# A two-layer decoder trunk on one core: transpose, router and last norm taken up by token half, the norm's scale and shift folded into the router's weights, the position bias read unreversed

## The chip, the core and the metric

The kernel runs on one core of a Trainium2 chip, as one program written engine by engine: TensorE (PE in the profile), VectorE (DVE), ScalarE (ACT), GpSimd (POOL) and SyncE (SP), each with its own list of instructions, tied together by counted semaphores. The metric is the device time of one execution in microseconds.

## The reference

256 tokens of 1024 values pass through two layers. Each layer has a mixer and a hierarchical mixture of experts, and each of the four results is added to the stream and normalised:

```python
for i in range(2):
    mix = mamba2_mixer(h, ...)        if i == 0 else dilated_attention(h, q_w, k_sh, v_sh, o_w, rel_bias)
    h = layer_norm(DN_ALPHA * h + mix, ln_g[i, 0], ln_b[i, 0])     # (x - mean) * rstd * g + b
    ffn = hier_moe(h, ...)
    h = layer_norm(DN_ALPHA * h + ffn, ln_g[i, 1], ln_b[i, 1])

def hier_moe(h, group_w, group_b, expert_w, expert_b, gate_w, up_w, down_w):
    g_logits = t @ group_w + group_b                    # 4 groups, the best one is taken
    e_logits = einsum('nd,gde->nge', t, expert_w) + expert_b     # 8 experts a group, the best two
    # hid = silu(t @ gate_w[e]) * (t @ up_w[e]); out += gate * (hid @ down_w[e]), for the chosen e
```

The mamba mixer (layer 0) ends with `y @ out_w` (2048 rows), the attention (layer 1) with `o @ o_w` (1024 rows). The attention adds to every logit a bias that depends on the head and on the distance between the two tokens alone (`rel_bias[bucket(distance)]`), and drops forbidden distances. Everything is float32.

## The kernel before

**Tiling.** The 256 tokens are two tiles of 128 (`t` = 0, 1, the token halves); 1024 values are eight blocks of 128 (`KD`). `h` holds the stream with tokens on partitions, `hT` the same with values on partitions, as the matmuls need it. A result for one token half is two PSUM banks of 128x512 (`c` = 0, 1, the column halves).

**Weights.** SP loads all big weights in 2 MB slabs into a ring of six slots (`ring`). A slot is loaded when the semaphore `w_used` says that its slab before was consumed; the order on SP is that of use: the in-projection, z and out-projection slabs, the experts of layer 0, k, q, v and o weights, the experts of layer 1. For the dense layers a weight is split into a high and a low part, so that three fast matmuls give float32 accuracy: ACT writes the high part into the next slot (`high_chunk`, L367), POOL or DVE the low one (`low_chunk`, L374), quarter by quarter.

**A layer's experts** (`experts`, `expert_pair`). Router logits come from `hT` by 16 matmuls (L661). A chain of small DVE steps (L1407 to L1478) finds the groups, the experts and each token's rank. Tokens are then gathered per expert by a matmul with a 0/1 matrix (L590), and the experts are done two at a time: gate (first calls of L600), up (later calls of L600), down (L637), and a matmul that puts the result back on the tokens (L650, L651, `COMBINE`), added by DVE (L1376). The first pair's experts are guessed from the router's biases, so that its six slabs can be loaded ahead; every later pair's slabs are asked for only when the routing is known and the slot is free. A pair is 12 MB of weights.

**Norms** (`layer_norm` on DVE, n = 0 to 3). DVE adds the mixer's banks to the stream (L1297), takes statistics (L1298 to L1300), POOL raises to the power -0.5 (L874), DVE normalises (L1288). PE transposes the normalised tile (`normed`, L578), ACT and DVE bring it to `hT` with scale and shift applied per partition (`copy_hT`, L1024, L1317), and POOL applies scale and shift to `h` itself (L892, L894). After the last norm DVE does that for the first half (L1309, L1310) and POOL for the second. `keep_clock` (L569) are matmuls whose result nobody reads.

**What sets the order around the change.** Each engine's list is written out by hand. On PE the out-projection (`out_block`, L547) takes row blocks 0 to 11 for both halves, then 12 to 15 for half 0 and then for half 1, and signals DVE once a half (`mix_mm`, L562). The o-projection (L804) is alike.

**The bias.** PE multiplies a one-hot table by `rel_bias` (L447), DVE adds the forbidden distances (L1166), and POOL writes the result, one row of 384 a head, to memory (`toeplitz_rows`, L831). Later POOL reads it back so that partition p starts p values further on (L881); that gives the rows in reversed order. After the experts of layer 0 PE turns them by eight matmuls with a reversed unit matrix (L717), and ACT copies the result (L1085).

## Time and profile before

| | us |
|---|---|
| median of three runs | 1325.91 |
| lowest, highest | 1323.99, 1326.39 |
| the profiled execution | 1322.74 |
| its span, first to last instruction | 1320.9 |

| engine | busy us | share of the span |
|---|---|---|
| PE, matmuls | 1248.8 | 95% |
| PE, weight loads | 751.5 | 57% |
| DVE | 458.3 | 35% |
| ACT | 326.6 | 25% |
| POOL | 230.6 | 17% |

The core moved 422.09 MB, 320 GB/s over the span. The page's 40 slices show two long stretches at 429 GB/s, one for each layer's experts, and a mean granted TensorE clock of 0.977 of full speed. The span is read in stages: the in-projection to about 104 us, the state-space part to 207, the out-projection to 254, the routing to 284, the experts of layer 0 to 747, the attention to 901, the routing of layer 1 to 930, its experts to 1305, and the end.

### The profile page before, as it was taken

How to read it: one execution, taken by the hardware profiler on the slowest of the kernel's cores; microseconds unless marked ns; L12 is line 12 of the kernel's file. 1: busy time of each engine (PE TensorE's matmuls, PEld its weight loads, DVE VectorE, ACT ScalarE, POOL GpSimd, SP SyncE). 2: the span in 40 equal slices, each digit the busy share in tenths (PEclk: the TensorE clock that was granted, in tenths of full speed). 3: DMA queues.
4: the chain of work that ended last, by engine and by line, in shares of the span. 5: the costliest groups of instructions: out<-in, count | busy, mean ns of one | idle time of the engine just before them, and what ended most of it. 6: DMA issues, size and time to landing. Idle time of an engine off the chain costs nothing.

```text
span 1320.9 us, 17126 instructions
## 1 busy us (share of the span) xinstructions
PE 1248.8 (95%) x6624; PEld 751.5 (57%) x6624; DVE 458.3 (35%) x978; ACT 326.6 (25%) x529; POOL 230.6 (17%) x116
## 2 busy tenths in 40 slices
PE   6898989999999999999999899998999999999994
PEld 6897777655444454544444387866544554444452
DVE  3753674532222222222222324454222222222224
ACT  4674446111111111111111355440211111111100
POOL 1364558210000000000000386413000000000002
PEclk9998999989999999999999999998999999999997
DMA  9331115949999999999999633056699999999991
GB/s 362 157 121 64 65 64 193 357 170 429 428 429 429 429 429 429 428 429 429 429 429 429 284 125 131 26 209 276 248 429 429 429 429 428 428 429 429 429 428 73
DMA packets 32948, 422.09 MB, mean 320 GB/s; under 512 B 3424, under 2 KB 5616, under 8 KB 7824
## 3 DMA queue, kind: packets, MB, share of 16 engines
q1 hardware_dynamic: 30736, 414.04, 75.1%
q10 hardware_dynamic: 1616, 5.43, 1.2%
q0 software_dynamic: 560, 2.12, 0.5%
q8 instruction: 24, 0.39, 0.1%
q14 instruction: 12, 0.10, 0.0%
HBM read 420.51 MB, written 1.07 MB: 319 GB/s over the span
## 4 chain that ended last, share of the span: by engine, by line
PE 43%; issue 39%; DVE 6%; POOL 4%; PEld 3%; ACT 2%; DMA 1%; PEldq 1%; POOLq 0%; DVEq 0%; SPq 0%; ACTq 0%
PE bank L600 15%; PE bank L637 7%; PE bank L590 4%; PE bank L420 4%; PE bank L741 4%; POOL split_ring L374 3%; PEld bank L547 2%; PE bank L739 2%; DVE arena L1244 1%; PEld bank L804 1%; PE bank L650 1%; PE bank L661 1%; DMA ring<-in_in_w 1%; PE bank L651 1%; DVE arena L1210 1%
## 5 line engine op out<-in xcount | busy, mean ns | idle before, releaser
L600 PE MATMUL bank<-ring,arena 128*64 128x512 f32 x1856 | 442.2, 594 | 0.0
L600 PEld LDWEIGHTS bank<-ring,arena 128*64 128x64 f32 x1856 | 169.3, 137 | 252.5 <-issue 225.0
L374 POOL TENSOR_TENSOR split_ring<-ring,split_ring 128x1024 fp32r<-128x1024 f32 x56 | 142.5, 2576 | 540.4 <-ACT split_ring L367 540.4
L637 PE MATMUL bank<-ring,arena 128*64 128x512 f32 x928 | 206.3, 595 | 1.7 <-DVE arena L1363 1.7
L637 PEld LDWEIGHTS bank<-ring,arena 128*64 128x64 f32 x928 | 65.6, 137 | 120.6 <-issue 116.9
L1376 DVE TENSOR_TENSOR arena<-arena,bank 128x512 f32<-128x512 f32 x116 | 71.9, 682 | 162.4 <-PE bank L651 162.4
L590 PE MATMUL bank<-arena 128*128 128x128 f32 x928 | 116.7, 280 | 2.8 <-DVE arena L1439 2.8
L590 PEld LDWEIGHTS bank<-arena 128*128 128x128 f32 x928 | 109.7, 194 | 2.9 <-issue 2.9
L1371 DVE SCALAR_TENSOR_TENSOR split_arena<-bank,arena,split_arena 128x512 fp32r<-128x512 f32 x58 | 40.9, 747 | 174.4 <-ACT split_arena L1048 174.4
L1048 ACT ACTIVATE split_arena<-bank,arena 128x512 fp32r<-128x512 f32 x58 | 36.7, 683 | 251.2 <-PE bank L637 251.2
L1359 DVE TENSOR_TENSOR arena<-arena,bank 128x512 f32<-128x512 f32 x29 | 20.0, 690 | 197.1 <-PE bank L600 197.1
L874 POOL TENSOR_TENSOR arena<-arena 128x1 f32<-128x1 f32 x8 | 5.2, 658 | 456.2 <-DVE arena L1300 456.2
L420 PE MATMUL bank<-split_arena 128*128 128x256 f32 x552 | 73.6, 292 | 3.6 <-DVE arena L1210 2.4
L1040 ACT ACT_TABLE_LOAD x27 | 34.6, 1283 | 169.5 <-PE bank L600 169.5
L420 PEld LDWEIGHTS bank<-split_arena 128*128 128x128 f32 x552 | 70.3, 198 | 5.0 <-DVE arena L1210 2.6
L1043 ACT ACTIVATE split_arena<-bank 128x256 fp32r<-128x256 f32 x29 | 11.1, 383 | 247.7 <-DVE arena L1361 247.7
L367 ACT ACTIVATE split_ring<-ring 128x1024 fp32r<-128x1024 f32 x64 | 63.2, 1048 | 10.5 <-issue 6.4
L741 PE MATMUL bank<-split_arena,split_ring 128*128 128x256 f32 x384 | 50.8, 292 | 3.9 <-ACT split_arena L1028 2.6
L650 PE MATMUL bank<-split_arena 128*128 128x512 f32 x116 | 48.3, 416 | 3.3 <-DVE split_arena L1371 3.3
L741 PEld LDWEIGHTS bank<-split_arena,split_ring 128*128 128x128 f32 x384 | 48.6, 197 | 4.7 <-issue 3.4
L495 PE MATMUL bank<-split_ring,split_arena 128*128 128x512 f32 x192 | 46.4, 400 | 2.9 <-issue 2.8
L547 PE MATMUL bank<-split_ring,split_arena 128*128 128x512 f32 x192 | 45.6, 395 | 1.4 <-DVE split_arena L1233 1.0
(259 smaller groups left out, 1227.5 us busy)
## 6 DMA issues: line engine op xcount, KB each, us to landing
ring<-in_gate_w SPq DMA_DIRECT2D x58, 2048.0 KB, 18.0
ring<-in_up_w SPq DMA_DIRECT2D x58, 2048.0 KB, 18.1
ring<-in_down_w SPq DMA_DIRECT2D x58, 2048.0 KB, 15.3
ring<-in_in_w SPq DMA_DIRECT2D x9, 2048.0 KB, 15.6
ring<-in_out_w SPq DMA_DIRECT2D x4, 2048.0 KB, 8.6
ring<-in_kv_w SPq DMA_DIRECT2D x4, 2048.0 KB, 8.1
ring<-in_q_w SPq DMA_DIRECT2D x2, 2048.0 KB, 10.5
ring<-in_o_w SPq DMA_DIRECT2D x2, 2048.0 KB, 7.8
```

The lines of the kernel that those rows point to most:

```text
L367: nc.scalar.activation(split_ring[:, (j + 1) % RING, c * CH:(c + 1) * CH], ring[:, j % RING, c * CH:(c + 1) * CH], ACT.Copy).then_inc(w_fu ...
L374: unit.tensor_tensor(split_ring[:, j % RING, here], ring[:, j % RING, here], split_ring[:, (j + 1) % RING, here], ALU.subtract).then_inc(d ...
L420: last = mm(bank[i % 2][:, 0:S], w[:, k, :], a[:, k, :], start=n == 0 and k == 0, stop=n == 2 and k == KD - 1)
L495: mm(bank[2 + t][:, :], a[:, k, t * P:(t + 1) * P], w[:, k, :], start=k == 0 and n == 0, stop=k == KD - 1 and n == 2)
L547: mm(bank[4 + 2 * t + c][:, :], a[:, i, t * P:(t + 1) * P], w[:, i % 4, c * 512:(c + 1) * 512], start=i == 0 and n == 0, stop=i == 15 and ...
L590: last = mm(bank[half][:, k * P:(k + 1) * P], h[:, t, d:d + P], sel[:, t, :], start=t == 0, stop=t == TB - 1)
L600: last = mm(bank[out_bank][64 * e:64 * e + 64, :], exT[:, k, 64 * e:64 * e + 64], wide(base + first + e)[:, k, :], start=k == 0, stop=k == ...
L637: last = mm(bank[5 + c][64 * e:64 * e + 64, :], hidT[:, k, 64 * e:64 * e + 64], tall(base + 4 + e)[:, k, c * 512:(c + 1) * 512], start=k = ...
L650: mm(bank[b][:, :], selT[:, t * P:(t + 1) * P], y_high[:, cc], start=True, stop=False)
L741: last = mm(bank[u % 2][:, 0:S], w[:, k, (n % 4) * P:(n % 4 + 1) * P], a[:, k, :], **ends)
L1371: V.scalar_tensor_tensor(y_low[:, cc], bank[5 + c][:, :], slot_gate[:, 0:1], y_high[:, cc], ALU.mult, ALU.subtract).then_inc(m["y_low"], 1)
L1376: V.tensor_tensor(a, a, bank[b][:, :], ALU.add).then_inc(m["added"], 1)
```

## The change

- **Out-projection and o-projection.** Row blocks 8 to 11 are done for token half 0, then 12 to 15 for half 0, one column half after the other; then 8 to 11 for half 1, the transposes of half 0's normalised tile, 12 to 15 for half 1's column half 0, the router logits of half 0, and 12 to 15 for column half 1. `mix_mm` is signalled per column half, by the last matmul instead of by a drain. The o-projection signals per column half too; its transposes and logits follow half by half. The spare matmuls ahead of the second transpose are gone.
- **Router.** `hT` is a plain copy of the transposed normalised tile. The scale is multiplied into the router's weights once (DVE, in the in-projection stage), and shift times weights, a sum over 1024 rows, is made by 16 matmuls and added to the router's bias (`folded`). The logits are 40 wide: four padding columns with a bias of -3.0e38 take the place of a fill and a copy.
- **Place of the second gather.** The second half of the first gather is behind the small matmul for the expert list.
- **Last pair of a layer.** Down is done for column half 0, then 1; in the last pair the put-back of half 0 stands amid half 1. DVE takes the statistics between the additions. At the end of layer 0's experts, ACT's first two high quarters of the k weights stand between the two high parts of the result, and POOL's fourth low quarter behind the norm.
- **Last norm.** Four fused DVE instructions, (x - mean) * scale and * rstd + shift for each half, in place of six steps on DVE and POOL.
- **Bias.** The scratch is written 128 times a head, (16, 128, 384), by the same POOL instruction, and read with a stride of 383, which gives the rows in the right order; the read stands after the low quarters of out-projection row blocks 4 to 7. Eight matmuls and eight ACT copies are gone.

In the diff, a line of "..." marks what is left out.

```diff
-        toeplitz_rows = nc.dram_tensor("toeplitz_rows", (AH, 384), F32).ap()
+        toeplitz_rows = nc.dram_tensor("toeplitz_rows", (AH, P, 384), F32).ap()
+        folded = take(2 * RC)
...
                     last.then_inc(dt_mm, 1)
+                    for L in range(2):
+                        for k in range(KD):
+                            c, b = C_RW + (L * KD + k) * RC, C_LNB + 2 * L * KD + k
+                            mm(bank[7][:, 400 + L * RC:400 + (L + 1) * RC], cst[:, b:b + 1].to_broadcast([P, P]),
+                               cst[:, c:c + RC], start=k == 0, stop=k == KD - 1)
...
+            for i in range(8, 12):
+                out_block(i, (0,))
             pe.wait_ge(yT_rest, 16)
+            def last_blocks(t):
+                for c in range(2):
+                    for i in range(12, 16):
+                        last = out_block(i, (t,), (c,))
+                    last.then_inc(mix_mm, 1)
+                    if t and c == 0:
+                        router_logits(0, 0)
...
+            last_blocks(0)
+            for i in range(8, 12):
+                last = out_block(i, (1,))
+            last.then_inc(w_used, 2)
+            turn_normed(0, 0)
+            last_blocks(1)
...
-                keep_clock(idle[t], 4 - t_bank(n - 1))
...
-                for k in range(4):
-                    for c in range(2):
+                for c in range(2):
+                    for k in range(4):
...
+                        if c and k == 1 and not following:
+                            combine(0)
+                    if c == 0:
+                        last.then_inc(m["down_first"], 1)
...
-                mm(bank[i % 2][:, :], cst[:, C_REV:C_REV + P], bias[:, 2 * i:2 * i + 2, :], start=True,
-                   stop=True).then_inc(att["rev"], 1)
...
-            normed(3, (0, 3))
+            turn_normed(1, 0)
+            router_logits(1, 0)
+            turn_normed(1, 1)
+            router_logits(1, 1)
...
-                    pool.dma_start(toeplitz_rows, trow[:, :]).then_inc(tb_out, 16)
+                    pool.dma_start(toeplitz_rows, trow.unsqueeze(1).to_broadcast([AH, P, 384])).then_inc(tb_out, 16)
...
+                if i == 1:
+                    pool.wait_ge(tb_out, 16)
+                    pool.wait_ge(y_ready, G)
+                    skewed = bass.AP(tensor=toeplitz_rows.tensor, offset=toeplitz_rows.offset + P - 1,
+                                     ap=[[383, P], [P * 384, AH], [1, S]])
+                    pool.dma_start(bias[:, :, :], skewed).then_inc(tb_in, 16)
...
                 for c in range(2):
+                    if c == 1 and split_next:
+                        for chunk in (0, 1):
+                            high_chunk(act, J_ATT, chunk, q + 1)
...
-            high_chunks(4)
-            for i in range(8):
-                act.wait_ge(att["rev"], i + 1)
-                A(bias[:, 2 * i:2 * i + 2, :], bank[i % 2][:, :].rearrange("p (h c) -> p h c", h=2),
-                  ACT.Copy).then_inc(att["bias"], 1)
...
+                    V.tensor_tensor(w, w, gain.unsqueeze(2).to_broadcast([P, KD, RC]), ALU.mult)
+                V.tensor_tensor(folded[:, :], bank[7][:, 400:400 + 2 * RC], row[:, R_RB:R_RB + 2 * RC], ALU.add)
...
+            def last_norm():
+                for t in range(TB):
+                    link(V.scalar_tensor_tensor(h[:, t, :], yacc[:, t, :], lnst[:, 24 + 2 * t:25 + 2 * t],
+                                                lnw[:, 0, :], ALU.subtract, ALU.mult))
+                    dve.wait_ge(rstd_ready, G + TB * 3 + t + 1)
+                    V.scalar_tensor_tensor(h[:, t, :], h[:, t, :], lnst[:, 28 + t:29 + t], lnw[:, 1, :],
+                                           ALU.mult, ALU.add).then_inc(h_final[t], 1)
...
+                rest(0)
+                add(0)
+                add(1)
+                dve.wait_ge(m["added"], q * 4 + 3)
+                column_sums(lnst, yacc, 0, 0)
+                rest(1)
+                column_sums(lnst, yacc, 1, 0)
+                for t in range(TB):
+                    add(2 + t)
+                    dve.wait_ge(m["added"], q * 4 + (4 + t))
+                    column_sums(lnst, yacc, t, 1)
+                    variance(lnst, t)
...
-                link(V.tensor_copy(gpad[:, :, 0:4], lg[:, :, 0:4]))
```

PE, from the out-projection to the routing of layer 0, before (L547 out-projection, L480 transposes of the last y group, L578 transposes of the normalised tile, L569 spare matmuls, L661 router logits):

```order
L547 MATMUL bank<-split_ring,split_arena 128x512 x96
L480 MATMUL bank<-arena 128x128 x8
L547 MATMUL bank<-split_ring,split_arena 128x512 x96
L578 MATMUL bank<-arena 128x128 x8
L569 MATMUL bank<-arena 128x512 x3
L578 MATMUL bank<-arena 128x128 x8
L661 MATMUL bank<-arena 128x36 x16
L569 MATMUL bank<-arena 128x512 x3
```

The same place now (L557 out-projection, L490 the y transposes, L599 transposes of the normalised tile, L590 router logits, L615 spare matmuls):

```order
L557 MATMUL bank<-split_ring,split_arena 128x512 x96
L490 MATMUL bank<-arena 128x128 x8
L557 MATMUL bank<-split_ring,split_arena 128x512 x72
L599 MATMUL bank<-arena 128x128 x8
L557 MATMUL bank<-split_ring,split_arena 128x512 x12
L590 MATMUL bank<-arena 128x40 x8
L557 MATMUL bank<-split_ring,split_arena 128x512 x12
L599 MATMUL bank<-arena 128x128 x8
L590 MATMUL bank<-arena 128x40 x8
L615 MATMUL bank<-arena 128x512 x3
```

The transposes and logits of half 0 stand amid the out-projection's last 24 matmuls; behind the out-projection only half 1's are left, and only one block of spare matmuls.

PE, the last expert pair of a layer, before (L637 down, L650 and L651 the put-back, ISA and REGISTER_ALU the program's own semaphore waits):

```order
L637 MATMUL bank<-ring,arena 64x512 x16
L647 ISA
L650 MATMUL bank<-split_arena 128x512
L651 MATMUL bank<-split_arena 128x512
L650 MATMUL bank<-split_arena 128x512
L651 MATMUL bank<-split_arena 128x512
L647 REGISTER_ALU
L650 MATMUL bank<-split_arena 128x512
L651 MATMUL bank<-split_arena 128x512
L650 MATMUL bank<-split_arena 128x512
L651 MATMUL bank<-split_arena 128x512
```

The same place now (L692 down, L683 and L684 the put-back):

```order
L692 MATMUL bank<-ring,arena 64x512 x12
L679 ISA
L683 MATMUL bank<-split_arena 128x512
L684 MATMUL bank<-split_arena 128x512
L683 MATMUL bank<-split_arena 128x512
L684 MATMUL bank<-split_arena 128x512
L692 MATMUL bank<-ring,arena 64x512 x4
L679 REGISTER_ALU
L683 MATMUL bank<-split_arena 128x512
L684 MATMUL bank<-split_arena 128x512
L683 MATMUL bank<-split_arena 128x512
L684 MATMUL bank<-split_arena 128x512
```

The first four put-back matmuls moved ahead of the last quarter of down.

DVE, from the last addition of layer 1's last pair to the end, before (L1376 addition, L1298 to L1300 statistics, L1288 normalise, L1309 and L1310 scale and shift of half 0):

```order
L1376 TENSOR_TENSOR arena<-arena,bank 128x512
L1486 REGISTER_ALU
L1298 BN_STATS arena<-arena 128x6 x2
L1299 BN_AGGR arena<-arena 128x2
L1300 TENSOR_SCALAR arena<-arena 128x1
L1298 BN_STATS arena<-arena 128x6 x2
L1299 BN_AGGR arena<-arena 128x2
L1300 TENSOR_SCALAR arena<-arena 128x1
L1288 TENSOR_SCALAR arena<-arena 128x1024 x2
L1309 TENSOR_TENSOR arena<-arena 128x1024
L1310 TENSOR_TENSOR arena<-arena 128x1024
```

The same end now, from the third addition's statistics on (L1446 the fourth addition, L1340 to L1345 statistics, L1370 and L1373 the fused last norm):

```order
L1340 BN_STATS arena<-arena 128x6
L1344 BN_AGGR arena<-arena 128x2
L1345 TENSOR_SCALAR arena<-arena 128x1
L1446 TENSOR_TENSOR arena<-arena,bank 128x512
L1464 REGISTER_ALU
L1340 BN_STATS arena<-arena 128x6
L1344 BN_AGGR arena<-arena 128x2
L1345 TENSOR_SCALAR arena<-arena 128x1
L1370 SCALAR_TENSOR_TENSOR arena<-arena 128x1024
L1373 SCALAR_TENSOR_TENSOR arena<-arena 128x1024
L1370 SCALAR_TENSOR_TENSOR arena<-arena 128x1024
L1373 SCALAR_TENSOR_TENSOR arena<-arena 128x1024
```

The statistics of half 0 moved ahead of the last addition, and of half 1 only one column half is left behind it; two multiply-add pairs of 1024 columns close the list, one pair for each token half, and POOL's two instructions of 1024 columns are gone.

## Rows read from the trace of the kernel before

**Rows 1.** Windows: busy us (instructions) by engine, PEclk, DMA share, GB/s.

```profile
298.00:500.00 202.00, 202.00 (x1041) 100.08 (x1040) 51.30 (x93) 29.28 (x43) 0.00 (x0) 1.00 1.01 429
```

**Rows 2.** Timeline, start and length in us: SP's first load behind the first pair.

```profile
291.43 0.94 SPq L319 DMA_DIRECT2D ring<-in_gate_w  x2
```

**Rows 3.** Timeline of PE, in-projection stage, the matmuls of the same kind.

```profile
19.41 3.65 PE L442 MATMUL bank<-arena 128*128 128x32 f32 x32
```

**Rows 4.** The bias scratch: transfers (KB, us to landing), timeline, chain of waits.

```profile
arena<-toeplitz_rows POOLq DMA_DIRECT2D x1, 2048.0 KB, 15.9
toeplitz_rows<-arena POOLq DMA_DIRECT2D x1, 24.0 KB, 3.0
...
47.95 0.69 POOL L831 DMA_DIRECT2D toeplitz_rows<-arena  x1
...
114.42 4.24 DVE arena L1244 x16
```

**Rows 5.** Timeline, out-projection to the gather of layer 0.

```profile
242.36 11.69 PE L547 MATMUL bank<-split_ring,split_arena 128*128 128x512 f32 x48 [0.23 <-issue]
...
258.08 0.81 DVE L1288 TENSOR_SCALAR arena<-arena 128x1024 f32<-128x1024 f32 x1 [0.67 <-POOL arena L874]
...
261.69 5.90 PE L661 MATMUL bank<-arena 128*128 128x36 f32 x32 [1.65 <-DVE arena L1317]
...
267.40 5.47 PE L569 MATMUL bank<-arena 128*128 128x512 f32 x6
...
267.90 1.83 DVE L1410 COPY arena<-arena 128x8 f32<-128x8 f32 x1
...
273.91 0.41 PE L669 MATMUL bank<-arena 128*128 128x32 f32 x2 [1.04 <-DVE arena L1432]
...
276.41 5.44 PE L590 MATMUL bank<-arena 128*128 128x128 f32 x32 [1.39 <-DVE arena L1439]
```

**Rows 6.** Timeline, the same stretch of layer 1.

```profile
895.37 5.79 PE L804 MATMUL bank<-split_ring,split_arena 128*128 128x512 f32 x24 [0.23 <-issue]
...
908.79 7.01 PE L661 MATMUL bank<-arena 128*128 128x36 f32 x32 [1.65 <-DVE arena L1317]
...
914.44 2.35 POOL L894 TENSOR_TENSOR arena<-arena 128x1024 f32<-128x1024 f32 x1
...
916.11 0.71 DVE L1410 COPY arena<-arena 128x8 f32<-128x8 f32 x1
...
923.49 3.81 PE L590 MATMUL bank<-arena 128*128 128x128 f32 x32 [1.38 <-DVE arena L1439]
```

**Rows 7.** Windows of 2 us, columns as in rows 1; PEclk is third from the right.

```profile
264.00:266.00 2.00, 2.00 (x11) 2.00 (x11) 0.00 (x0) 0.00 (x0) 2.00 (x2) 0.50 1.05 436
908.00:910.00 2.00, 1.21 (x6) 1.24 (x7) 0.73 (x4) 0.46 (x2) 1.92 (x2) 0.51 1.00 426
```

**Rows 8.** Timeline, last pair of layer 0 to the first attention projection.

```profile
735.39 7.48 PE L637 MATMUL bank<-ring,arena 128*64 128x512 f32 x32 [0.86 <-DVE arena L1363]
...
745.20 9.33 POOL L374 TENSOR_TENSOR split_ring<-ring,split_ring 128x1024 fp32r<-128x1024 f32 x4 [475.50 <-ACT split_ring L367]
...
747.81 7.42 PE L717 MATMUL bank<-arena 128*128 128x512 f32 x16 [1.20 <-DVE arena L1376]
...
755.07 1.70 DVE L1288 TENSOR_SCALAR arena<-arena 128x1024 f32<-128x1024 f32 x2 [3.66 <-POOL arena L874]
...
761.20 12.82 PE L741 MATMUL bank<-split_arena,split_ring 128*128 128x256 f32 x92 [1.10 <-ACT split_arena L1028]
```

**Rows 9.** Timeline, last pair of layer 1 to the end.

```profile
1293.30 7.43 PE L637 MATMUL bank<-ring,arena 128*64 128x512 f32 x32 [0.88 <-DVE arena L1363]
...
1305.64 1.43 DVE L1298 BATCH_NORM_STATS2 arena<-arena 128x6 f32<-128x512 f32 x2
...
1307.42 1.41 DVE L1298 BATCH_NORM_STATS2 arena<-arena 128x6 f32<-128x512 f32 x2
...
1311.15 1.22 DVE L1309 TENSOR_TENSOR arena<-arena 128x1024 f32<-128x1024 f32 x1
...
1314.65 3.20 POOL L894 TENSOR_TENSOR arena<-arena 128x1024 f32<-128x1024 f32 x1
```

347 lines of the change are left out of this document (183 added, 164 removed).

## The prediction

> **What bounds the kernel now.** I read the windows of the stages first, then the timelines of the seams between them. In the experts' stage the core moves 429 GB/s with the DMA engines fully busy, while PE is busy too [rows 1]; a pair's 12 MB (12.6 million bytes) are 29.3 us at that rate. So that stage is as long as its loads, and neither a faster put-back nor a faster addition inside it is worth anything. But its stream of loads has a start: SP asks for the second pair's slabs only when the first pair's gate matmuls have freed their slots [rows 2], and those stand behind the routing. A microsecond saved between a mixer's last matmul and the gather therefore moves the whole stream by a microsecond, in both layers. The other places where nothing streams are the in-projection, the seam from layer 0's experts to the attention, and the end. The change touches all of them, and the sum is made seam by seam.
>
> **In-projection (slower).** Sixteen matmuls of 128x40 are added. The sixteen of 128x32 beside them took 3.65 us [rows 3]; by call that is 3.65, by column 4.56 at most, and I take 3.7, since the two sizes are near. I count it whole: PE is the engine that the convolution's pipeline follows here. DVE gets two multiplies of 128x320 and a small addition. A two-input instruction of 1024 columns took 1.22 [rows 9], so these are about 0.4, 0.4 and 0.2: 1.0 us, between 0 (if DVE waits anyway) and 2. Term: +4.7, between +3.6 and +6.6.
>
> **The scratch (no cost).** It is written 128 times: 3.15 MB in place of 24 KB. The issue ends at 48.6, and the first instruction of DVE that needs the space starts at 114.4, which leaves 65.8 us (the added 4.7 moves both). Bounds from rows 4: at the rate of the 2048 KB read, 15.9 us while other loads ran, it is 24 us; scaled from the small write, 128 x 3.0, it is 384. The 3.0 us is a small transfer's and I go by the read: hidden, at 0. POOL's issue grows toward a microsecond or so and lies in POOL's idle time. The read-back moves from 258 to about 225 and may slow the last out-projection slab a little; I take 0, at most 1.
>
> These 16 source rows are the place where a rule speaks against the change. The Trainium skill, SBUF — State Buffer, "Door 1: The DMA port swizzle", says that a transfer is only as fast as the ports that its partitions reach, 27.2 GB/s each; 16 neighbouring partitions reach four. An estimate by that page is 29 us, still less than half the time there is, so the sum would be the same and only the rival of a late scratch a little likelier than by the read alone. The trace of before has no large transfer from few rows, and no run so far shows it.
>
> **Layer 0, out-projection to gather.** Before: last matmul at 254.05 (242.36 + 11.69), second half normalised at 258.89, so a norm of 4.8; logits from 261.69 to 267.59, gather at 276.41 [rows 5]. Now the last matmul comes later by the transposes and logits of half 0 that stand ahead of it: eight transposes at about 1.1 (the gather's 32 passes of the same size took 3.81 [rows 6], 0.12 each, and the last one has to run out) and eight logits at 0.23 each [rows 3], 1.8. That is 257.0. Of the norm, one column half is done beforehand, an addition and a statistics pass of 0.7 each [rows 9], so 3.4 are left: 260.4. Transposes 1.1, a copy of 128x512 at 0.7: 262.2. Eight logits take 1.8 at the full clock and 3.5 at half (16 took 7.01 in layer 1, all at the lower level [rows 6, 7]): 264.0 to 265.7. The copy that vanishes was 1.83 [rows 5], so that from the end of the logits to the gather 8.82 become 7.0: 271.0 at best. But three spare matmuls stand behind the logits, 5.47 at half clock [rows 5], and from the mask on to the gather it is 2.5 (273.91 to 276.41): 265.7 + 5.5 + 2.5 = 273.7. The trace shows PE at half its clock here, 0.50 in the window from 264 on (1.2 of 2.4 GHz), after it waited for the norm and 1.65 us for the copies [rows 5, 7]; the wait for the norm is longer now. So I take nearly the slow figure: -3.0, between -2.4 and -5.4. Slots for up and down are freed up to 6 us later, 26 us before their use: no cost.
>
> **Layer 1, o-projection to gather.** No matmul is added ahead of the end at 901.16 [rows 6]. Half 0 is transposed and its logits are done by 904.7, while DVE does the second norm: 901.16 + 3.4 = 904.6. Transposes 905.7, copy 906.4, eight logits 908.2 (full) or 909.9 (half), against 915.80; 0.71 more for the copy that goes [rows 6]. That is -8.3 or -6.6. At half clock the spare matmuls take another 1. And POOL is now in the way: scale and shift of `h` start at 902.3, and four passes of 2.35 [rows 6] last until 911.9. The row to read is the vanishing copy: 1.83 us in layer 0, where POOL's last pass ended with it, but 0.71 in layer 1 [rows 5, 6], for 8 columns. Small DVE steps can be held by a POOL pass, here up to 2.3 us. I take -6.3, between -4.5 and -8.3.
>
> The Trainium skill, SBUF — State Buffer, "Who interferes with whom", says that a VectorE instruction with two inputs in SBUF waits while GpSimd reads SBUF. By that rule removing the copy moves the wait to the next subtraction, and of the copy's 1.83 us nothing would come back where POOL still runs. In layer 0 POOL is done before the routing starts and the term stays; in layer 1 the term would be -6.0, and without any such wait -8.3. The 1.83 agrees with the rule.
>
> **Layer 0's experts to the attention.** Before: down ends at 742.87, POOL's four low quarters last to 754.53 and hold the power step, the second normalise ends at 756.77; the bias matmuls lie beside that and end at 755.23 [rows 8]. Now: four put-back matmuls inside down add 1.0, so 743.9. Then high part 0.7, low part 0.75, two matmuls 0.5, addition 0.7, statistics 0.7, two small steps 0.4 (1307.07 to 1307.42 [rows 9]), and for half 1 addition, statistics, small steps 1.8, with 0.4 of hops: 749.9. POOL's three quarters, from about 741.6, end near 749. Power and two normalises end at 751.9: 4.9 earlier. What is late next is the clock. PE was kept busy by the 7.4 us of bias matmuls; now it waits some 5 us, and after such waits it ran at half [rows 7]. A slower stretch of three more microseconds costs 1.5: -3.4, between -1 and -5.
>
> **The end.** Before, POOL's last pass ends at 1317.85 [rows 9]. Now: down ends at 1300.73 + 1.0, the same 6.0 to DVE's last statistics give 1307.8, and four fused passes at 1.22 [rows 9] end at 1312.7: -5.1, between -4 and -6.
>
> **Sum.** 4.7 - 3.0 - 6.3 - 3.4 - 5.1 = -13.1. The profiled execution of 1322.74 (span 1320.9 and 1.8 around it) becomes 1309.6. The median before, 1325.91, is 3.2 above it, and the forecast for the median is 1325.9 - 13.1 = 1312.8.
>
> **Rivals.**
> - *The clock and POOL take most of it back* (0.12). For it: both layers' seams run at half clock already [rows 7], and three seams now have a longer wait for PE. Against it: more of PE's work lies within the seams. All slow ends: +6.6 - 2.4 - 4.5 - 1 - 4 = -5.3, so 1320.6.
> - *The earlier start is not returned by the loads* (0.06): the experts' stream would be held by something later than the first gate. Then only in-projection, seam and end count: 4.7 - 3.4 - 5.1 = -3.8, so 1322.1. For it: PE ran at its own pace for some pairs before the loads caught up. Against it: the loads themselves already follow each other without a gap from the first gate on [rows 1, 2].
> - *The scratch is not written in time* (0.04), slower. DVE would wait at 114 us. It decides when the write takes over 65.8 us, or is slower than 48 GB/s, and the kernel is slower than before from 65.8 + 13.1 = 79 us, 40 GB/s. At the small write's rate (24 KB in 3.0 [rows 4]) it would be 384 us, so 318 more and about 1631. Against it: the 3.0 us hold nearly no data.
> - *It does what it says* (0.78): 1312.8, its own range 1306 to 1319.
>
> **The numbers.** Terms added at their ends give -22 to -5; they will hardly all fall to one side, so I give 1304.5 to 1321. 0.2%, 2.7 us, is what a measurement can tell. Faster: 0.78, 0.12 and most of the second, 0.93; the same 0.03; slower 0.04.
>
> **What would show it.** Right: the first DVE pass of the state-space part as late as before plus 4 to 5 us and with no wait for the scratch; the gather of layer 0 near 278 (with the +4.7) and its distance from the out-projection's end shorter; of layer 1, mixer's end to gather 16 us in place of 22; last normalise of layer 0 nine us behind down in place of 14; last down to the end some 15 us. Wrong: a wait on POOL's transfer before 120 us, a gap in the loads behind the first gate, or half clock through the first attention projections for more than 6 us.

## The result

The kernel before took 1326.15 us in the median of 18 executions (1322.28 to 1330.25), the changed one 1321.64 of 18 (1315.79 to 1325.44), taken side by side. The ratio is 0.9967 [0.9955, 0.9979], which is 4.4 us: faster by more than the 0.2% that can be told from no change, but a third of the 13.1 us forecast, and 0.6 us above the range given. A second comparison of the same two kernels gave 0.9977 [0.9961, 0.9992]. The profiled execution took 1321.35 us (span 1319.5, clock 0.969); the one before 1322.74 (span 1320.9, clock 0.977).

Single traces differ by some us, so each kernel was traced twice. The table gives the length of each stage in both traces, the difference of the means, and the forecast.

| stage | before | changed | difference | forecast |
|---|---|---|---|---|
| start to the first z tile | 103.6, 106.6 | 110.4, 112.1 | +6.1 | +4.7 |
| to the out-projection | 103.5, 102.7 | 103.1, 103.3 | +0.1 | 0 |
| to the gather of layer 0 | 69.3, 69.3 | 68.4, 68.4 | -0.9 | -3.0 |
| to the gate | 7.8, 7.6 | 7.6, 6.2 | -0.8 | 0 |
| to layer 0's last down | 451.2, 450.8 | 451.0, 451.1 | 0 | 0 |
| to the first scores | 51.0, 51.1 | 49.6, 49.9 | -1.3 | -3.4 |
| to the o-projection | 91.6, 91.6 | 93.2, 93.2 | +1.6 | 0 |
| to the gather of layer 1 | 45.5, 45.5 | 41.0, 41.0 | -4.5 | -6.3 |
| to the gate | 6.1, 6.1 | 9.0, 7.5 | +2.1 | 0 |
| to layer 1's last down | 363.7, 364.0 | 363.5, 363.3 | -0.5 | 0 |
| to the end | 27.6, 27.6 | 22.9, 23.0 | -4.7 | -5.1 |
| sum | 1321.9 | 1319.2 | -2.8 | -13.1 |

The two experts' stages kept their length: the loads did hand every microsecond on. The gain was lost in the stages where nothing streams. Seven readings of the trace after say how; line numbers are those of the changed kernel.

First the in-projection, the timeline of PE, DVE and POOL (start, length, engine, line, operation, count, and in brackets the idle time ahead and what ended it); [rows 3] answer to its first line.

```profile
19.47 3.65 PE L447 MATMUL bank<-arena 128*128 128x32 f32 x32
22.96 4.79 PE L453 MATMUL bank<-arena 128*128 128x40 f32 x32
27.67 1.46 PE L457 MATMUL bank<-arena 32*16 32x384 f32 x2
...
51.37 1.94 DVE L1246 SCALAR_TENSOR_TENSOR arena<-arena 128x1 f32<-128x1 f32 x1
...
51.29 2.00 POOL L297 TENSOR_TENSOR split_arena<-ring,split_arena 128x1024 fp32r<-128x1024 f32 x1 [2.13 <-ACT split_arena L960]
...
55.04 4.56 PE L425 MATMUL bank<-split_arena 128*128 128x256 f32 x24 [1.44 <-issue]
```

The sixteen new matmuls (32 passes of PE) took 4.79 us, not 3.7. A DVE step on one column took 1.94 us where its neighbours take 0.16: it began 0.08 after a POOL pass and ended at 53.31, with that pass (53.29). The next convolution and so the next channel tile of PE were late by that.

The clock in the same place, windows of 2 us (columns as in rows 1):

```profile
23.00:25.00 2.00, 2.00 (x21) 2.00 (x20) 0.34 (x1) 0.00 (x0) 0.00 (x0) 1.00 1.00 426
25.00:27.00 2.00, 2.00 (x14) 2.00 (x13) 0.00 (x0) 0.00 (x0) 0.00 (x0) 0.61 0.99 418
27.00:29.00 2.00, 2.00 (x6) 0.72 (x5) 0.00 (x0) 0.00 (x0) 0.00 (x0) 0.50 0.99 418
```

At 1.00 PE did 21 passes of this size in 2 us, at 0.61 only 14. The clock fell to 1.2 GHz amid the small matmuls and stayed there into the tile behind them. The kernel before had such a stretch too: its windows show 0.50 from 24 to 26 us and 0.65 from 26 to 28, in the channel tile behind its own small matmuls.

Then layer 0's seam; [rows 5] answer to it.

```profile
260.86 3.02 PE L557 MATMUL bank<-split_ring,split_arena 128*128 128x512 f32 x12
269.39 1.97 PE L599 MATMUL bank<-arena 128*128 128x128 f32 x8 [5.50 <-DVE arena L1350]
271.19 3.64 PE L590 MATMUL bank<-arena 128*128 128x40 f32 x16
281.81 3.47 PE L632 MATMUL bank<-arena 128*128 128x128 f32 x16 [1.39 <-DVE arena L1523]
...
266.51 2.82 DVE L1350 TENSOR_SCALAR arena<-arena 128x1024 f32<-128x1024 f32 x1 [0.67 <-POOL arena L921]
276.10 0.19 DVE L1499 TENSOR_TENSOR arena<-arena 128x8 f32<-128x8 f32 x1
...
266.44 2.33 POOL L933 TENSOR_TENSOR arena<-arena 128x1024 f32<-128x1024 f32 x1
...
273.92 2.34 POOL L935 TENSOR_TENSOR arena<-arena 128x1024 f32<-128x1024 f32 x1
```

The normalise of half 1 took 2.82 us in place of 0.81. POOL had begun to scale half 0 of `h` 0.07 us before it. In POOL's list both power steps stand ahead of the four passes, so the first pass starts at the very moment at which DVE wants to normalise. PE then waited 5.50 us and did transposes and logits at half its clock.

Layer 1 shows the same; [rows 6] answer to it.

```profile
908.83 2.83 DVE L1350 TENSOR_SCALAR arena<-arena 128x1024 f32<-128x1024 f32 x1 [0.66 <-POOL arena L921]
917.97 0.65 DVE L1499 TENSOR_TENSOR arena<-arena 128x8 f32<-128x8 f32 x1
...
916.25 2.35 POOL L935 TENSOR_TENSOR arena<-arena 128x1024 f32<-128x1024 f32 x1
...
924.13 3.75 PE L632 MATMUL bank<-arena 128*128 128x128 f32 x16 [1.38 <-DVE arena L1523]
927.97 2.98 PE L632 MATMUL bank<-arena 128*128 128x128 f32 x16
```

The small subtraction ended with POOL's last pass (918.62 and 918.60). Behind it the gather ran at 0.50 in the windows from 924 on, where it had the full clock before, and PE was busy with it for 6.7 us in place of 3.8 (5.4 in the second trace).

The seam to the attention; [rows 8] answer to it.

```profile
756.04 3.53 PE L623 MATMUL bank<-arena 128*128 128x128 f32 x16 [4.05 <-DVE arena L1350]
766.37 11.27 PE L777 MATMUL bank<-split_arena,split_ring 128*128 128x256 f32 x80 [1.36 <-DVE split_arena L1397]
...
761.65 4.67 DVE L1397 TENSOR_TENSOR split_arena<-arena,split_arena 128x512 fp32r<-128x512 f32 x4
...
763.25 19.38 POOL L375 TENSOR_TENSOR split_ring<-ring,split_ring 128x1024 fp32r<-128x1024 f32 x8 [3.50 <-ACT split_ring L368]
```

And the view of line L1397 by itself (shortest, median and longest in ns):

```profile
L1397 DVE TENSOR_TENSOR split_arena<-arena,split_arena x4: 684/684/2867, 761.6 to 763.5; 128x512 fp32r<-128x512 f32 x4
```

Down to last normalise is 16.9 us (740.39 to 757.24) where it was 21.4, so the path that the prediction followed did shrink by 4.5. But PE had nothing to do for 4.05 us, its transposes took 3.53 in place of 1.98, and the four subtractions on DVE took 4.67 in place of 2.49: the fourth began at 763.5, just behind a POOL pass that began at 763.25, and took 2.87 in place of 0.68. PE waited for it. Later, at the end of the attention, the half clock lasted from 872 to 879 where it had lasted from 870 to 874.

The end, DVE's timeline; it takes the place of the last two of [rows 9]:

```profile
1311.34 1.28 DVE L1370 SCALAR_TENSOR_TENSOR arena<-arena 128x1024 f32<-128x1024 f32 x1
...
1315.18 1.28 DVE L1373 SCALAR_TENSOR_TENSOR arena<-arena 128x1024 f32<-128x1024 f32 x1
```

Four passes, and the last ends at 1316.46 where POOL's had ended at 1317.85, although down began 3.3 us later.

Last the write of the bias table: the list of transfers (KB each, us from issue to landing), and a window.

```profile
toeplitz_rows<-arena POOLq DMA_DIRECT2D x1, 3072.0 KB, 37.2
...
arena<-toeplitz_rows POOLq DMA_DIRECT2D x1, 2048.0 KB, 9.6
```

```profile
60.00:70.00 10.00, 10.00 (x88) 10.00 (x88) 7.29 (x15) 5.74 (x10) 3.99 (x2) 1.00 0.97 96
```

37.2 us between 53 and 91, of the 66 there were; no wait of DVE for it. In [rows 4] the small write took 3.0 and the read 15.9. The DMA engines were busy for 97% of the time and moved 96 GB/s.

### The profile page after: what moved, and what is told of

It reads as the page before. It is cut to its first block, busy times and chain, and to the rows that moved or that the text cites. A ratio compares the mean times of both kernels' runs of the same rounds, so it can differ in the third digit from the quotient of the medians.

```text
span 1319.5 us, 17121 instructions
## 1 busy us (share of the span) xinstructions
PE 1248.2 (95%) x6628; PEld 756.9 (57%) x6628; DVE 465.4 (35%) x971; ACT 324.6 (25%) x519; POOL 225.7 (17%) x114
## 4 chain that ended last, share of the span: by engine, by line
PE 83%; DVE 6%; issue 4%; POOL 3%; ACT 2%; DMA 1%; SPq 0%; ACTq 0%; DVEq 0%; POOLq 0%
PE bank L642 33%; PE bank L692 16%; PE bank L632 8%; PE bank L425 5%; PE bank L777 3%; POOL split_ring L375 3%; PE bank L683 2%; PE bank L557 2%; PE bank L684 2%; PE bank L775 2%; PE bank L840 1%; DVE arena L1303 1%; PE bank L669 1%; DMA ring<-in_in_w 1%; PE bank L661 1%
## 5 line engine op out<-in xcount | busy, mean ns | idle before, releaser
L692 PE MATMUL bank<-ring,arena 128*64 128x512 f32 x928 | 206.7, 596 | 1.7 <-DVE arena L1430 1.7
L1446 DVE TENSOR_TENSOR arena<-arena,bank 128x512 f32<-128x512 f32 x116 | 72.2, 681 | 182.0 <-PE bank L684 182.0
L692 PEld LDWEIGHTS bank<-ring,arena 128*64 128x64 f32 x928 | 65.0, 137 | 120.6 <-issue 117.0
L632 PE MATMUL bank<-arena 128*128 128x128 f32 x928 | 119.7, 283 | 2.8 <-DVE arena L1523 2.8
L1100 ACT ACTIVATE split_arena<-bank,arena 128x512 fp32r<-128x512 f32 x58 | 39.9, 687 | 231.2 <-PE bank L692 231.2
L1089 ACT ACTIVATE split_arena<-bank 128x256 fp32r<-128x256 f32 x29 | 11.1, 383 | 247.5 <-DVE arena L1428 247.5
L777 PEld LDWEIGHTS bank<-split_arena,split_ring 128*128 128x128 f32 x384 | 49.3, 199 | 5.9 <-POOL split_ring L375 2.5
L683 PE MATMUL bank<-split_arena 128*128 128x512 f32 x116 | 48.5, 418 | 3.4 <-DVE split_arena L1439 3.4
L505 PE MATMUL bank<-split_ring,split_arena 128*128 128x512 f32 x192 | 45.7, 397 | 2.9 <-issue 2.8
L1269 DVE SCALAR_TENSOR_TENSOR arena<-bank,arena 128x255 f32<-128x255 f32 (+2 forms) x72 | 34.8, 483 | 38.7 <-ACT arena L975 36.9
```

The source lines that it names most:

```text
L505: mm(bank[2 + t][:, :], a[:, k, t * P:(t + 1) * P], w[:, k, :], start=k == 0 and n == 0, stop=k == KD - 1 and n == 2)
L632: last = mm(bank[half][:, k * P:(k + 1) * P], h[:, t, d:d + P], sel[:, t, :], start=t == 0, stop=t == TB - 1)
L683: mm(bank[b][:, :], selT[:, t * P:(t + 1) * P], y_high[:, cc], start=True, stop=False)
L692: last = mm(bank[5 + c][64 * e:64 * e + 64, :], hidT[:, k, 64 * e:64 * e + 64], tall(base + 4 + e)[:, k, c * 512:(c + 1) * 512], start=k = ...
L777: last = mm(bank[u % 2][:, 0:S], w[:, k, (n % 4) * P:(n % 4 + 1) * P], a[:, k, :], **ends)
L1100: A(y_high[:, c * 512:(c + 1) * 512], bank[5 + c][:, :], ACT.Copy, scale=slot_gate[:, 0:1]).then_inc(m["y_high"], 1)
```

## The experiments

All ran beside the kernel before; the ratios are to it, and the number in brackets behind a median is that of the executions. Kernels are the changed one with one edit, where nothing else is said; the edits are shown in short form.

### Controls

> The changed kernel once more, beside the other kernels of this call. In four traces the same in-projection took different times (z tile at 110.4, 111.9, 113.6 and 111.8 us), by where its stretch at half clock lay. Theory A (the in-projection varies from run to run): z tile between 110 and 114, the seams to within 0.1 us of the first trace (mixer's end to gather 17.9 in both layers), ratio to the kernel before 0.995 to 0.999. Rival B (the trace read first was the rule and the other kernels are slower there for a reason of their own): z tile at 110.4 again, ratio 0.9967.

Measured: 1321.32 us (12 executions), ratio 0.9977. z tile at 112.1, mixer's end to gather 17.95 and 17.93 (17.93 and 17.92 in the first trace). Theory A. In eight traces of kernels with the new matmuls the z tile started at 110.4 to 113.6, and the matmuls took 4.8 to 7.0 us, by when the clock fell.

> The kernel before once more, for a second trace of its in-projection. Theory A (the first trace showed a short half-clock stretch there by luck: 24.0 to 27.4 us, and the executions' median lies 1.5 to 3.4 us above the profiled one): z tile later than 103.6, at 104 to 107, the rest of the kernel's stages to within 1 us. Rival B (it is always 103.6, and the spread lies elsewhere): z tile at 103.6. Ratio 1.000.

Measured: ratio 1.0 [0.9982, 1.0018]; z tile at 106.6. Theory A. The half clock was longer (22 to 30 us), and this time a DVE step met a POOL pass in the kernel before as well:

```profile
47.49 2.03 DVE L1189 CAST first<-arena 128x2 int32<-128x2 f32 x1
...
47.48 2.02 POOL L296 TENSOR_TENSOR split_arena<-ring,split_arena 128x1024 fp32r<-128x1024 f32 x1 [2.17 <-ACT split_arena L919]
```

### POOL's order

```diff
+ if n == 0 and t == 0:      # layer 0: half 0's scale and shift ahead of half 1's power
+     scale_shift(0)
+ if n == 2:                 # layer 1: all four passes behind half 1's normalise
+     pool.wait_ge(xn_ready, TB * n + 2)
```

> The changed kernel, with POOL's scale and shift of h in another place of its queue: in layer 0 half 0's two passes stand ahead of half 1's power step, in layer 1 all four stand behind the normalise of half 1. Theory A (a POOL pass holds DVE's normalise of half 1, which took 2.82 us in place of 0.81 in both layers): the normalise takes 0.8 in both layers and begins 0.65 behind the small step on the variance; gate matmuls of both layers start about 2 us earlier each, and the kernel is some 4 us faster than the changed kernel, near 1317.6. Rival B (the long normalise is the clock's or the trace's and not POOL's): it stays at 2.8, time as the changed kernel, 1321.6. Rival C (held later instead): the normalise is short, but the small steps of the routing or h itself wait for POOL, which now ends later in layer 1; then 2 us at most, 1319.6.

Measured: 1319.26 us (11), ratio 0.9969 [0.9955, 0.9982]. The trace (timeline of DVE and POOL in layer 1, after DVE's normalise in layer 0):

```profile
267.55 0.81 DVE L1358 TENSOR_SCALAR arena<-arena 128x1024 f32<-128x1024 f32 x1 [0.68 <-POOL arena L927]
...
907.47 0.81 DVE L1358 TENSOR_SCALAR arena<-arena 128x1024 f32<-128x1024 f32 x1 [0.66 <-POOL arena L927]
...
913.28 2.19 DVE L1509 TENSOR_TENSOR arena<-arena 128x8 f32<-128x8 f32 x1
917.02 0.93 DVE L1518 TENSOR_TENSOR arena<-arena 128x2 f32<-128x2 f32 x1
...
915.53 2.41 POOL L922 TENSOR_TENSOR arena<-arena 128x1024 f32<-128x1024 f32 x1
```

Both normalises are short: B is out, the hold was POOL's. Mixer's end to gather became 15.4 in layer 0 (17.9 without the edit). In layer 1 it became 17.3 only: two small steps were now held, 2.0 and 0.8 us, the last until POOL's last pass ended, which is rival C there. From z tile to end the trace has 1204.6 us, where the changed kernel's two have 1209.1 and 1206.8. The median does not show this gain: the ratio lies within the two of the changed kernel.

### Spare matmuls where PE waits

```diff
+ keep_clock(5, 4)      # ahead of turn_normed(0, 1)
+ keep_clock(2, 1)      # ahead of turn_normed(1, 1)
+ keep_clock(4, 2)      # behind layer 0's last put-back, ahead of normed()
```

> The changed kernel, with spare matmuls of 128x512 where PE waits: five ahead of the transposes of half 1 in layer 0 (it waited 5.5 us there), two in layer 1 (2.1 us), four behind the last put-back of layer 0 (4.0 us). Theory A (the wait is what brings half the clock): granted clock 1.0 through the transposes and logits behind them; transposes of 16 passes 1.1 in place of 2.0, logits 1.9 in place of 3.6, first attention projection without a half-clock stretch: 2.5 us in layer 0, 1.8 to 4 in layer 1, 3 in front of the attention, together 6 to 9, near 1314. Rival B (the clock falls for the small matmuls of the transposes and logits too, whatever stands ahead): the windows still show 0.5 within 3 us behind the wait, and at most 2 us come back, 1320 or more. Rival C: the spare matmuls are late themselves, up to +1.

Measured: 1323.63 us (12), ratio 0.999 [0.9973, 1.0007]: no gain at all, rather a loss. The timeline of layer 0's seam:

```profile
272.20 1.09 PE L599 MATMUL bank<-arena 128*128 128x128 f32 x8 [0.85 <-DVE arena L1353]
273.55 2.32 PE L590 MATMUL bank<-arena 128*128 128x40 f32 x16 [0.25 <-ACT arena L1065]
...
277.14 1.97 DVE L1502 TENSOR_TENSOR arena<-arena 128x8 f32<-128x8 f32 x1
...
276.74 2.34 POOL L938 TENSOR_TENSOR arena<-arena 128x1024 f32<-128x1024 f32 x1
```

The clock was kept: transposes 1.09 in place of 1.97, logits 2.32 in place of 3.64. All that DVE had of it was given back at the next small subtraction, which took 1.97 in place of 0.19, held until POOL's last pass ended (279.11 and 279.08). Mixer's end to gather stayed at 17.9 in layer 0 and 18.0 in layer 1. So POOL's four passes, tied to the second power step, set the length of the seam; with a slower PE they only coincide with it.

In front of the attention the expectation missed as well. PE's timeline there:

```profile
759.13 1.09 PE L624 MATMUL bank<-arena 128*128 128x128 f32 x8 [0.62 <-DVE arena L1353]
...
769.12 11.36 PE L779 MATMUL bank<-split_arena,split_ring 128*128 128x256 f32 x80 [2.66 <-DVE split_arena L1400]
```

The windows show the full clock from 752 to 770, but the four subtractions on DVE still took 4.66, PE now waited 2.66 us for them (1.36 and 1.92 in the changed kernel's traces), and last down to first scores became 49.3 us in place of 49.6 and 49.9. So the clock by itself gives back 0.3 to 0.5 us in that seam, and not the 3 expected: with the clock kept, PE waits for the subtraction beside the POOL pass. No run takes that meeting away, so what it costs by itself is not shown.

Scores to o-projection took 91.5 in place of 93.2, as in all six traces with spare matmuls (91.3 to 91.6). That they are the reason is not shown: the changed kernel with the quarter write below has none and took 91.5 as well, and the kernel before with the second write took 93.1, with a stretch at half clock from about 829 to 833. The in-projection of this run, whose code is the changed kernel's, was the slowest of all (z tile 113.6); why is not known.

### Both together, with and without the third repair

The third repair is the bias summed on DVE; it is tried alone under the next heading.

> The changed kernel with POOL's order and the spare matmuls, the bias folded by the sixteen matmuls as in the change. Theory A (the two hold the seams side by side): mixer's end to gather of layer 0 15.4 or a little less, of layer 1 16.6, attention 91.5; the stages behind the in-projection together 9 us shorter than the changed kernel's, ratio 0.991 to 0.993. Rival B (the gain of the kernel with all repairs came from the in-projection only): ratio 0.996 or more.

Measured: 1317.39 us (6), ratio 0.9941 [0.9921, 0.9962]. Mixer's end to gather 15.1 and 16.6, attention 91.6. From z tile to end 1203.6 us, where the changed kernel's two traces have 1209.1 and 1206.8: 4.3 less, half of the 9 expected. POOL's order alone had 1204.6 there, and seams of 15.4 and 17.3; so the spare matmuls, worth nothing by themselves in these seams, added 0.4 and 0.7 us to it. Theory A in kind, not in size.

> POOL's order and the bias summed on DVE as tried one by one, and spare matmuls only where PE waits with them: three ahead of half 1's transposes in layer 0, four behind layer 0's last put-back, four (layer 0) and six (layer 1) behind the logits. Theory A (POOL's four passes and the half clock bound layer 0's seam side by side, so that taking away one gave nothing or half, and both together give the sum): mixer's end to gather of layer 0 near 13 us in place of 17.9 (15.4 with POOL's order alone, 17.9 with spare matmuls alone), gate of layer 1 2 us earlier than with the order alone, attention 1.6 shorter; ratio near 0.989, some 1311. Rival B (they overlap): layer 0's seam stays at 15.4, ratio 0.993, 1316.

Measured: 1312.18 us (6), ratio 0.9904 [0.9877, 0.9931]. The total is as theory A had it, the way there is not: layer 0's seam is 15.5, not 13. (The trace is of an execution of 1305.2, 7 us below the median.) What ends the seam now is the routing's own chain on DVE, with one more hold by POOL's last pass, until 264.24:

```profile
259.57 1.98 PE L589 MATMUL bank<-arena 128*128 128x40 f32 x16 [0.25 <-ACT arena L1071]
261.38 3.68 PE L614 MATMUL bank<-arena 128*128 128x512 f32 x8
267.28 0.41 PE L714 MATMUL bank<-arena 128*128 128x32 f32 x2 [2.22 <-DVE arena L1531]
...
262.82 1.43 DVE L1514 TENSOR_TENSOR arena<-arena 128x8 f32<-128x8 f32 x1
```

### The sixteen matmuls

```diff
- mm(bank[7][:, 400 + L * RC:...], cst[:, b:b + 1].to_broadcast([P, P]), cst[:, c:c + RC], ...)   # x16
+ V.tensor_tensor(product, w, shift, ALU.mult); V.tensor_reduce(partial, product, AX.X, ALU.add)  # each layer
+ mm(bank[3][:, 0:2 * RC], ones, partial, start=True, stop=True)            # once, in the out-projection
```

> The changed kernel, but the folded bias is summed on DVE (product with the shift, sum over the eight blocks, at the end of the in-projection) and one matmul of 80 columns sums over the partitions late in the out-projection; the sixteen matmuls of 128x40 are gone. Theory A (they cost what the trace shows: 4.8 us of PE, and the stretch at half clock that they lengthen by 3 us; and a small DVE step held 1.8 us by a POOL pass that now meets it): the first tile behind them starts near 24 us in place of 29.1, the z tile some 5 to 7 us earlier, and the kernel is 5 to 6.5 us faster than the changed one, near 1316. Rival B (the in-projection is not what sets the pace there; loads or the state-space part absorb it): the z tile comes earlier but the out-projection does not, time 1320 to 1322. Rival C (the DVE work at the end of the in-projection now lies on the path): half comes back, 1319.

Measured: 1314.77 us (7), ratio 0.9939 [0.9917, 0.9962], 4 to 5 us less than the changed kernel. The tile behind started at 24.3 us. But the z tile came only 1 to 3 us earlier, at 109.3: the clock stayed low until 31, a small step was held 1.85 by a POOL pass, and PE had two waits of 1.2 and 1.8 (the second comes back below). The amount is nearest to A's 5 to 6.5; the trace shows less of it than the executions do.

> The kernel before, with the sixteen matmuls of 128x40 behind the step-size product, their result unused; DVE gets nothing more. Theory A (the time of the in-projection's growth is theirs: 4.8 to 7.0 us of PE, and a longer stretch at half clock): z tile 5.5 to 8 us later than 103.6, ratio 1.004 to 1.006. Rival B (DVE's new steps and the small step that is held by a POOL pass are the larger part): z tile at most 4 us later, ratio 1.003 or less.

Measured: 1331.64 us (6), ratio 1.0052 [1.0034, 1.0071], which is 6.9 us; z tile at 110.5. Theory A: the matmuls alone (6.42 us here, where they take 4.8 to 7.0 in the traces of the changed kernel and its variants) are enough for the in-projection's growth, without DVE's new steps.

### The write of the bias table

> The kernel before, with a second write of the bias table behind the first, 128 copies of each row (3072 KB), read by nobody; DVE and POOL wait for both. Theory A (the write is hidden, as predicted; 37 us in the changed kernel's trace, between 53 and 90): ratio 1.000, PE's waits of the in-projection as before, DVE's first pass of the state-space part not later. Rival B (it holds the DMA engines at 97% of their time for 97 GB/s, and PE's code or the weights behind it come late, as two idle times of 1.2 and 1.8 us without a releaser in one experiment's trace suggest): z tile 1 to 3 us later than 103.6, ratio 1.001 to 1.002.

Measured: 1328.22 us (12), ratio 1.0027 [1.001, 1.0045]. Once more:

> The kernel before with the second, 3072 KB write once more. Theory A: ratio 1.002 to 1.003 again, and two waits of 1.2 and 1.8 us without a releaser in PE's in-projection. Rival B (the first result was the luck of clock and meeting times): ratio 1.000 to 1.001, no such waits.

Measured: 1328.0 us (12), ratio 1.0021 [1.0007, 1.0036]. So the write costs the kernel before about 3 us, clear of no change in both intervals. Its first trace had lost 2.8 us before the write began, by clock and by a held step; the second had not, and shows this in PE's timeline:

```profile
77.23 2.16 PE L421 MATMUL bank<-split_arena 128*128 128x256 f32 x16
80.74 1.23 PE L421 MATMUL bank<-split_arena 128*128 128x256 f32 x8 [1.35 <-issue]
```

PE stands still amid a channel tile, behind 16 of its 24 matmuls, where the code has no wait and the profile names no releaser. The second wait that was expected, of 1.2 us, is not there.

```diff
- toeplitz_rows: (AH, P, 384), one read back        + toeplitz_rows: (AH, 32, 384), four reads of 32 partitions
```

> The changed kernel with 32 copies of each row of the bias table in place of 128 (768 KB written), read back by four transfers of 32 partitions, issued by POOL behind its last low chunk. Theory A (the write alone cost 3.6 us in the kernel before by its 37 us of busy DMA engines): the same 2 to 4 us come back, ratio near 0.9945 where the changed kernel has 0.997 to 0.998. Rival B (the write is hidden, and what the write-alone kernel lost was the meeting of a small DVE step with a POOL pass ahead of the write, and the clock): as the changed kernel, ratio 0.997.

Measured: 1320.88 us (12), ratio 0.9977 [0.9961, 0.9993], as the changed kernel: rival B.

> The kernel with POOL's order, the bias summed on DVE and the spare matmuls (ratio 0.9904), with the quarter write. Theory A (the write costs): 2 to 4 us less, ratio near 0.988. Rival B: 0.990 again.

Measured: 1307.24 us (5), ratio 0.9861 [0.9832, 0.9891], against 0.9904 with the full write: towards A, though the intervals overlap, and the read-back is changed as well.

> As e10_spread (0.9856), with the full write of 128 copies and one read back. Theory A (the write costs 3 to 5 us): ratio 0.989, and waits of PE without a releaser between 50 and 90 us. Rival B (it is hidden): 0.985 to 0.987.

Measured: 1311.18 us (6), ratio 0.9895 [0.9872, 0.9917], against 0.9856 [0.9827, 0.9884] with the quarter: towards A again, and again the intervals overlap. PE's timeline:

```profile
75.93 2.13 PE L428 MATMUL bank<-split_arena 128*128 128x256 f32 x16
80.16 1.22 PE L428 MATMUL bank<-split_arena 128*128 128x256 f32 x8 [2.09 <-issue]
```

Four of the five traces with the full write and without the sixteen matmuls have this wait, 1.35 to 2.09 us, at the same instruction of PE's list (the fifth is the trace of the execution that ran 7 us below its kernel's median); none of the six with the write and the matmuls ahead, none without the full write. A wait tied to a place in the list, with no releaser, while the DMA engines are 97% busy, would fit PE's own code being fetched late. That is argued, not shown. What the runs show is that the write costs the kernel before about 3 us; the two pairs with the repairs point the same way, with 5 to 6; and in the changed kernel it costs nothing that can be measured.

### Small matmuls in two portions

```diff
- if i == 1: sixteen matmuls of 128x32
+ if i in (1, 2): eight of them, for one token half
```

> As the one before it (quarter write), with the sixteen matmuls of 128x32 of the step sizes spread: eight behind the second channel tile, eight behind the third. Theory A (a row of small matmuls is what brings the half clock from 24 us on): no half-clock stretch between 20 and 36 us, z tile at 101 to 102, 1.5 to 3 us less than without the spread. Rival B (the stretch comes from what stands before, PE's waits until 16.5 us, or at random): the stretch is there in the same way and the time is the same.

Measured: 1305.36 us (5), ratio 0.9856 [0.9827, 0.9884]. Windows of this kernel between 20 and 28 us, and then those of the one without the spread:

```profile
20.00:24.00 4.00, 4.00 (x36) 4.00 (x36) 2.68 (x4) 1.64 (x3) 0.25 (x1) 1.00 1.00 426
24.00:28.00 4.00, 4.00 (x32) 3.32 (x31) 2.93 (x5) 1.93 (x3) 2.00 (x1) 1.00 1.02 426
```

```profile
20.00:24.00 4.00, 4.00 (x30) 3.84 (x30) 2.68 (x4) 1.69 (x3) 0.30 (x1) 0.80 0.97 414
24.00:28.00 4.00, 4.00 (x15) 2.83 (x14) 0.00 (x0) 0.00 (x0) 0.00 (x0) 0.50 1.05 442
```

z tile at 101.9 in place of 104.9: theory A in the trace; the medians differ by 1.9 us, inside the intervals. A warning: the trace of the kernel with full write and unspread matmuls (ratio 0.9904) had no half clock there either (z tile 102.1), so one pair of traces does not prove the spread.

This is the fastest kernel of the study, 1.4% below the kernel before and about 1.2% below the changed one.

### The end undone

> The changed kernel with the last norm as it was before: both halves normalised by DVE, scale and shift of half 0 on DVE and of half 1 on POOL; the last pair's put-back amid down stays. Theory A (the prediction's term for the end, minus 5.1, is due to the fused passes in the main; the trace shows 4.7 between last down and the end): POOL's two passes of 2.35 return, of which one was beside DVE's; the kernel is 2.5 to 4.5 us slower than the changed kernel, near 1325. Rival B (the end gained by the put-back amid down, and the fused passes, 1.28 each in place of the 0.8 of a normalise, gave little): at most 1 us slower, 1322.

Measured: 1325.43 us (12), ratio 1.0015 [1.0004, 1.0026], 5 to 6 us slower than the changed kernel. Last down to end is 26.5 in place of 22.9: 3.6 for the fused passes, and so 1.1 of the 4.7 for the rest. Theory A by the trace; the medians differ by more than its 2.5 to 4.5. DVE and POOL side by side:

```profile
1316.62 3.25 DVE L1378 TENSOR_TENSOR arena<-arena 128x1024 f32<-128x1024 f32 x1
...
1315.60 3.19 POOL L931 TENSOR_TENSOR arena<-arena 128x1024 f32<-128x1024 f32 x1 [1.00 <-DVE arena L1355]
```

Here both lose: alone DVE's pass takes 1.22 and POOL's 2.35.

## Why the prediction was wrong, step by step

Of the 10.3 us between the forecast and the traces, 3.9 were lost in layer 1 from the o-projection to the gate, 3.7 between layer 0's last down and the o-projection, 2.1 in layer 0's seam (0.8 came back behind it) and 1.4 in the in-projection.

**In-projection.** Predicted +4.7 (3.6 to 6.6), measured +6.1 in the stage and +6.9 in the time of the matmuls alone. The term was mis-sized: by call or by column at the full clock, from [rows 3]. The row was right for its own place; of the sixteen more behind it the later ones ran at half the clock. The prediction weighed the clock in every seam, but not here, where PE had no wait.

**The scratch.** "Hidden, at 0" held in the changed kernel within what can be told, but the reason given, that DVE has 66 us to spare, was not the only thing to ask. The price was looked for at DVE and showed up at PE, in another setting. The write took 37.2 us; the read's rate had given 24. The Trainium skill, SBUF — State Buffer, "Door 1: The DMA port swizzle", gave 29 by an estimate, which is nearer. The read-back took 9.6 and cost nothing.

**Layer 0, out-projection to gather.** Predicted -3.0, measured -0.9. The last matmul came 3.4 us later for the work put ahead of it, for 2.9 predicted. The step "of the norm, 3.4 are left" failed: 5.5 were left, as POOL's first pass held the normalise for 2.0. "The wait for the norm is longer now", hence the half clock, was right, and the spares behind the logits (4.50) were hidden by DVE's chain.

**Layer 1, o-projection to gather.** Predicted -6.3, measured -4.5 up to the gather and -2.4 up to the gate. The same 2.0 of POOL is in it; the prediction had four passes start at 902.3 and never asked what DVE would be doing then. They started at 908.8, since both power steps stand ahead of them in POOL's list. The rest, 2.1 (2.8 and 1.4 in the two traces), is the gather at half clock: the prediction ended its term at the gather and took what follows as fixed.

The section of the Trainium skill on which the prediction leaned, SBUF — State Buffer, "Who interferes with whom", says besides the rule on two inputs that a tensor_scalar in a two-port mode and a GpSimd instruction shut each other out for a whole instruction, and that the one issued first wins. By that half of it the normalise, one input of 1024 columns in 0.81 us, was in danger as well; the trace agrees (2.82 us, issued 0.07 behind). Only the half on two inputs was used, and only for the small steps. Nor does the row that was said to agree with it bear on it: the 1.83 us of [rows 5] are a copy, with one input.

**Layer 0's experts to the attention.** Predicted -3.4, measured -1.3, and +1.6 within the attention. The normalise ended 4.5 earlier, near the 4.9 worked out. The step "What is late next is the clock" failed, as the clock is not all that is late next. It did fall, for longer than the three microseconds allowed (from 752 to 760 and from 762 to 770, where there had been one stretch from 761 to 765), and the bias matmuls that went had kept it up. But with the full clock given back to it the seam was only 0.3 to 0.5 us shorter, as PE then waited longer for the last of DVE's four subtractions, 2.87 us in place of 0.68 beside a POOL pass. The prediction had no term for these 2.2 us, which come near the 2.1 that are missing; how the two share them no run shows. The 1.6 within the attention go with a longer stretch at half clock at its end (872 to 879, where it had been 870 to 874); what brings that stretch is not known.

**The end.** Predicted -5.1 (-4 to -6), measured -4.7: right, with fused passes of 1.28 us for the 1.22 taken from [rows 9].

**The rivals.** The outcome is nearest to the first, at 0.12: the clock and POOL take most back, 1320.6. Its mechanism is what the runs show; its terms were still too kind in layer 0. That a clock or POOL effect would add to all seams at once was given too little weight, since the same two engines stand behind every term.

## What to carry to other kernels

When work on an idle engine is moved or its partner made faster, draw both engines' queues against each other on the new times: a pass on POOL that meets a short step on DVE costs the rest of the pass, whatever the step's size. Where two things hold a seam side by side, taking away one of them may show nothing: in layer 0's seam the spare matmuls gave 0, POOL's order 2.5 us, and both together 2.9. Try both before dropping the idea. Work that costs nothing on PE may still be what keeps its clock, so look up what the windows show before it goes; and then ask whether the seam waits for PE at all, since in front of the attention the clock alone gave back 0.3 to 0.5 us.

## What the hardware showed unexpectedly

- DVE is held to the end of a POOL pass also for instructions with one input: a normalise of 128x1024 (2.82 for 0.81 us), a cast of 2 columns (2.03 for 0.17) and, in the kernel before, a copy of 8 columns (1.83).
- PE's clock fell from 1.00 to 0.50 amid small matmuls while PE had no wait of its own, and not at the same time in each trace: the in-projection with the sixteen matmuls took 110.4 to 113.6 us in eight traces. The executions of one kernel spread over 2.3 to 11.1 us.
- 3 MB written from 16 partitions took 37 us, with the DMA engines 97% busy at 96 GB/s from 60 to 70 us. In four of five traces with that write and without the sixteen matmuls PE stood still for 1.4 to 2.1 us at a fixed place of its list; why is not shown.
